# Half B's sums behind both uses of half A, layer norm's sums ahead of the projections, an earlier copy of output weights

### What does this kernel compute?

```python
h = rmsnorm(x, norm_mix_g[l]) * (1 + sc1) + sh1          # norm 0 of a layer's two
# layer 0: one projection to [a_lin | a_gate | b_in]
a = a_lin * sigmoid(a_gate)
a_conv = depthwise_causal_conv(ext_a, dw_a) + db_a       # 31 taps
a_out = silu(layernorm(a_conv, ln_g, ln_b))
b_out = einsum(pooled, w_pool) * pool_scale              # causal means over 2, 4, 8, 16 tokens
y = concatenate([a_out, b_out]) @ w_out
# layer 1: one projection to [Bg | Cg | xt]
y = (bg * depthwise_causal_conv(cg * xt, dw_c)) @ w_out  # 3 taps
x = x + g1 * y
h = rmsnorm(x, norm_ffn_g[l]) * (1 + sc2) + sh2
x = x + g2 * peer(h, ...)     # queries, two key scores, top 16, then 128 groups of U and V
```

### What does the change do?

Half B's sums move behind pair (1,0) on PE; ACT takes pair (1,0) ahead of its root and modulation, and DVE's counts follow. On PE the rows of ada slot 20 and turn 5 move ahead of the first pool products; the sums of layer norm and of its squares move ahead of the projections u0 and u1, and are no longer cut in two. On ACT `high(0, 1.0)` moves from behind the last pool take to right behind `take_rows(5)`, and turn 5 is taken ahead of all pool takes. On DVE `low(0, 1.0)` comes one step sooner, and the last pool read two steps sooner.

```diff
@@ first_slot, PE
-                    if (i, h) == (0, 0):
+                    if (i, h) == (1, 0):
                         half_sums(norm, 1, begin("dve"))
@@ layer 0, PE
+                    ada_rows(20)
+                    ada_turn(5)
                     pe.wait_ge(pool_in, 16)
                     pe.wait_ge(pooled, 1)
                     for g in range(KA - 1):
                         pool_branch(g)
-                    ada_rows(20)
-                    ada_turn(5)
                     ada_rows(21)
                     pool_branch(KA - 1)
                     ada_rows(22)
...
                     u_sum, u_sq, u0, u1 = (begin("dve") for _ in range(4))
+                    column_sums(u_sum, CONV, range(KA), KA, conv_ready, 1, EA_PAD).then_inc(mm_done, 1)
+                    column_sums(u_sq, SQ, range(KA), KA, sq_ready, KD + 1).then_inc(mm_done, 1)
                     pe.wait_ge(turn_read, TURNS)
                     split_ready(0)
                     pe.wait_ge(dve_read, 1 + KA)
-                    column_sums(u_sum, CONV, range(KA // 2), KA, conv_ready, 1, EA_PAD)
                     project(u0, 0, 0, range(KA, KD), True, False)
                     project(u1, 1, 0, range(KA, KD), True, False)
-                    column_sums(u_sum, CONV, range(KA // 2, KA), KA, conv_ready, 1, EA_PAD).then_inc(mm_done, 1)
-                    column_sums(u_sq, SQ, range(KA), KA, sq_ready, KD + 1).then_inc(mm_done, 1)
                     split_ready(1)
@@ layer 0, ACT
                     take_rows(5)
-                    for g in range(KA - 1):
+                    high(0, 1.0)
+                    take_turn(5)
+                    for g in range(KA):
                         take_pool(g)
-                    take_turn(5)
-                    take_pool(KA - 1)
-                    high(0, 1.0)
                     take_rows(6)
@@ norm 1, ACT
                     take_in_pair(0, 0)
+                    take_in_pair(1, 0)
                     modulate_half(1, 1)
                     high(1, U_SCALE)
-                    for i, h in ((1, 0), (0, 1), (1, 1)):
+                    for i, h in ((0, 1), (1, 1)):
@@ norms 0 and 2, ACT
                 take_pair(0, 0)
+                take_pair(1, 0)
                 modulate_half(2 * l, 1)
-                take_pair(1, 0)
@@ norm 1, DVE (later: KD - 1 becomes KD - 2)
-                    w.take("act")
+                    w.take("act", 2)
                     half_norm(1, 1, lambda s, k: HM[1][:, s, k, COLS[1]])
@@ the taps, DVE
-                        if n in (54, 60):
+                        if n in (54, 58):
...
-                        if n == 57:
+                        if n == 56:
                             low(0, 1.0)
```

More of the change, by code:

```diff
@@ L1583, in _ @@
                 else:
-                    w.take("act", KD - 1)
+                    w.take("act", KD - 2)
                     wide = T + EC_PAD
@@ L1654, in _ @@
                 low(1, U_SCALE)
-                w.take("act", 2 * NQ)
+                w.take("act", 2 * NQ - 1)
                 def find(best, index, scores_of, n):
```

### What did one profiled run look like?

One profiled execution on the slowest core, in us unless ns is written; L12 is line 12 of the kernel. 1 busy time (PEld: TensorE's weight loads), 2 busy tenths in 40 slices (PEclk: granted clock), 3 DMA queues, 4 the chain that ended last, 5 costly groups with the idle time before them and its releaser, 6 DMA issues.

```text
span 3654.5 us, 72966 instructions
## 1 busy us (share of the span) xinstructions
PE 3591.3 (98%) x31812; PEld 3011.9 (82%) x31812; DVE 2617.5 (72%) x4106; ACT 1013.7 (28%) x929; POOL 11.9 (0%) x34
## 2 busy tenths in 40 slices
PE   8789999999999999999999999999999999999998
PEld 5478888888888888888888888888888888888887
DVE  5979556556656888888865795565666488888887
ACT  3143333343342111111132433333343311111111
POOL 0000000000000000000000000000000000000000
PEclk9899999999999999999999999999999999999999
DMA  9822346364567455444423224464564765545551
GB/s 372 350 96 80 125 167 213 142 219 156 199 198 312 190 198 201 193 189 189 153 93 103 96 82 165 165 211 151 189 214 169 264 250 196 195 189 194 200 197 37
DMA packets 201131, 667.25 MB, mean 183 GB/s; under 512 B 11985, under 2 KB 157537, under 8 KB 157665
## 3 DMA queue, kind: packets, MB, share of 16 engines
q1 hardware_dynamic: 195504, 663.68, 48.8%
q10 hardware_dynamic: 5392, 0.56, 0.1%
q0 software_dynamic: 32, 0.01, 0.0%
HBM read 514.72 MB, written 149.49 MB: 182 GB/s over the span
## 4 chain that ended last, share of the span: by engine, by line
PE 91%; DVE 5%; DMA 2%; ACT 1%; issue 1%; SPq 0%; DVEq 0%; ACTq 0%
PE PS L771 38%; PE PS L815 38%; PE PS L630 5%; PE PS L801 3%; PE PS L737 2%; PE PS L618 1%; PE PS L680 1%; PE PS L711 1%; DVE ring L1391 1%; DMA ring<-whole_w 1%; PE PS L834 1%; ACT ring L1004 1%; DVE H L1367 0%; DMA arena<-gates_dram 0%; DMA arena<-whole_w 0%
## 5 line engine op out<-in xcount | busy, mean ns | idle before, releaser
L771 PE MATMUL PS<-X,ring 128*128 128x272 f16 x12288 | 1436.9, 279 | 2.4 <-ACT arena L1190 2.4
L815 PE MATMUL PS<-arena,ring 128*128 128x272 f16 x11904 | 1379.2, 279 | 2.2 <-DVE ring L1391 1.1
L771 PEld LDWEIGHTS PS<-X,ring 128*128 128x128 f16 x12288 | 1198.9, 98 | 221.1 <-issue 2.8
L815 PEld LDWEIGHTS PS<-arena,ring 128*128 128x128 f16 x11904 | 1164.6, 98 | 216.8 <-issue 2.8
L1391 DVE SCALAR_TENSOR_TENSOR ring<-ring 128x4096 f16<-128x4096 f32 x148 | 654.7, 4423 | 544.9 <-ACT ring L1004 536.4
L1004 ACT ACTIVATE ring<-ring 128x4096 f16<-128x4096 f32 x148 | 535.1, 3615 | 1174.2 <-PE PS L815 1137.5
L1803 DVE TENSOR_TENSOR ACC<-PS,ACC 128x544 f32<-128x544 f32 x496 | 351.4, 719 | 204.1 <-PE PS L815 204.1
L1216 ACT ACTIVATE H<-PS 128x544 f32<-128x544 f32 x256 | 159.7, 624 | 975.9 <-PE PS L771 975.9
L1793 DVE TENSOR_TENSOR arena<-arena 128x544 f32<-128x544 f32 x256 | 292.7, 1143 | 44.9 <-DMA arena<-act_dram 44.9
L1797 DVE TENSOR_TENSOR arena<-arena 128x544 f16<-128x544 f32 x256 | 185.8, 726 | 8.7
L737 PE MATMUL PS<-X,ring 128*128 128x272 f16 x1152 | 139.0, 281 | 3.9 <-DVE ring L1391 3.9
(11 more groups left out here) (177 smaller groups left out, 1779.0 us busy)
## 6 DMA issues: line engine op xcount, KB each, us to landing
ring<-U SPq DMA_DIRECT2D x64, 2048.0 KB, 10.6
ring<-V SPq DMA_DIRECT2D x64, 2048.0 KB, 7.8
act_dram<-H SPq DMA_DIRECT2D x64, 1088.0 KB, 5.0
gates_dram<-ACC SPq DMA_DIRECT2D x68, 1024.0 KB, 5.5
arena<-gates_dram SPq DMA_DIRECT2D x32, 2176.0 KB, 9.4
arena<-act_dram SPq DMA_DIRECT2D x64, 1088.0 KB, 5.0
ring<-split_w SPq DMA_DIRECT2D x17, 2048.0 KB, 7.8
arena<-whole_w SPq DMA_DIRECT2D x11, 2048.0 KB, 12.1
```

The lines of the kernel that those rows point to most:

```text
L771: mm = pe.matmul(ps_halves(u)[:, half, :], parts[lane][:, pu, k * 512 + j * P:k * 512 + (j + 1) * P], H16[:, k, half, ph, :], start=(k == ...
L815: mm = pe.matmul(ps_halves(u)[:, half, :], parts[lane][:, pv, j * D + c * P:j * D + (c + 1) * P], WT[:, grp, pw, j, half * HALF:(half + 1) ...
```

### How fast was the old version?

| | |
|---|---|
| median of 3 runs | 3655.35 us (3654.51 to 3655.46) |
| profiled execution, its time | 3656.29 us |
| its span, first to last instruction | 3654.5 us |
| mean granted TensorE clock | 0.993 |
| PE busy | 3591.3 us (98%) |
| DVE busy | 2617.5 us (72%) |
| ACT busy | 1013.7 us (28%) |
| bytes read / written in HBM | 514.72 / 149.49 MB |

### What did the forecast say?

PE, busy 98% of the span, was taken as the bound. Norms 15.0 plus clock 4.5 less layer norm and copy 8.0 made 11.5 us slower: 3655.35 + 11.5 = 3666.9 us, range for 8 in 10 3658 to 3675.

### What happened to the run time?

The edit hardly moved the run time (+0.31%).

The changed kernel takes 3666.48 us (median of 10 runs, 3665.43 to 3669.11) against 3655.4 (10 runs, 3653.71 to 3659.43): the ratio is 1.0031, interval 1.0023 to 1.0039, so it is 11 us slower and clear of the 0.2% that can be told from no change. The prediction was 3666.9 us. The profiled execution took 3667.74 us, its span 3666.0, 11.5 more than before.

What follows compares the result with a forecast made beforehand.

Steps and rivals of the forecast that it cites:

- nothing is left to cover the chain: Norm 0, before half B: with pair (1,0) ahead of the sums, PE waits 1.19 + 5.57, some 6.7 us.
- The shift itself: Norms 0, 1 and 2: half B starts later by 5.57, 3.9 and 5.57 us, 15.0 us in all.
- The clock: Behind the three new waits: PE restarts at the low clock, 1.5 us each, 4.5 in all, between 0 and 7.2.
- the row from 169.40 to 172.20: Clock term: another low stretch said to show 2.8 us from start to end, part of such stretches falling into the wait.
- Layer norm and the copy: Layer 0's convolution end and layer norm: earlier copy and sums first gain 8.0 us, ends 10.0 and some 4.
- The step on DVE: End of layer 0's convolution: the 4.26 us wait before `low(0, 1.0)` goes, and the last tap ends at 182.0.
- the one on the root: Layer norm of layer 0: the root comes at 192.2, the first split at 202.7.
- my mean between 4.5 and 8.0: Layer norm's squared sums: 4.51 us at full clock, hidden, or 8.0 at the lower, 2.4 us late; a mean was taken.
- One end of my range: Layer norm, low end: squared sums and half the projections after at the lower clock, PE resumes near 206, gain some 4.
- 1: Norms and layer norm: full clock cost, little layer norm gain; 15.0 + 7.2 - 4 = 18.2 slower, 3673.6 us; chance 0.17.
- 2: After the queries: PE's waits there, 6.3 us, give the shifts back; 5.2 us slower, 3660.6 us; chance 0.09.
- rival 3: Norms 0 and 2: the store of X covers later sums; not slower, -2.6 us, 3652.8 us; chance 0.06.

Runs made afterwards that it cites:

- e1: Kernel before with only the norms' part: half B's sums behind both pairs of half A at norms 0, 1 and 2; 3675.22 us, ratio 1.0055.
- e2: Changed kernel with the norms' order put back, leaving the earlier copy and layer norm's sums first; 3646.55 us, ratio 0.9976.
- e6: Kernel before with half B's sums in the middle of pair (1,0), behind 4 of its 8 k, at norms 0, 1 and 2; 3663.68 us.
- e5: Changed kernel with 24 useless matmuls behind half B's sums at norms 0, 1 and 2, filling PE's waits; 3666.98 us, ratio 1.0028.
- e3: e2 with layer norm's sums cut in two again around u0 and u1, so only the earlier copy stays; 3651.31 us, ratio 0.9989.
- e4: e2 with the copy as before, so only layer norm's sums ahead of u0 and u1 stay; 3651.7 us, ratio 0.9989.
- e10: e5 with 7 more useless matmuls in PE's 1.97 us wait before the query weights, in both layers; 3663.9 us, ratio 1.0021.
- e9: e1 with the filling of e5, useless matmuls in PE's waits at the three norms; 3674.81 us, ratio 1.0052.
- e11: e2 with half B's sums inside pair (0,0) at norms 0 and 2, plus 7 useless matmuls before the query weights; 3645.2 us, ratio 0.9972.

### Why was the prediction right?

**The norms.** The step "nothing is left to cover the chain" is shown by e1, e2 and e6: the wait is 1.19, 3.77 and 6.56 us with the sums one, one and a half, and two pairs into the slot. The shift itself was 5.4, 3.8 and 5.4 us by the ledger less the slow restarts; 5.57, 3.9 and 5.57 were predicted. It is passed on whole, as said. The 0.2 us that are missing at norm 0 are a term that I gave nothing: before, ACT's weight copy and a take stood between DVE's reading of the sums and the root; now ACT is free, and from that reading to half B are 6.45 us (257.82 - 251.37) in place of 6.64.

**The clock.** This term was too small: 13.28, 14.16 and 13.15 us in place of 11.28 are 2.0, 2.9 and 1.9, together 6.7 us, where 4.5 was taken from a range of 0 to 7.2. The single restart of norm 1 lies above the 2.4 us that I had taken as the upper end for one. That the low clock makes these pairs slow, and not DVE's feeding them, is shown by e5: with the wait filled they run in 11.28 us while the splits come as before. The reason for taking less than 2.4 us each was a misreading: the row from 169.40 to 172.20 does not show a low stretch from start to end, since its clock is 0.50 throughout; the stretch begins before it and ends behind it.
**Layer norm and the copy.** 8.2 us by the ledger, 8.6 (5 to 12, by the interval) in e2, 8.0 predicted. The step on DVE is right (no wait before `low(0, 1.0)`, last tap at 181.75, 182.0 predicted), and so is the one on the root: 191.99, predicted 192.2. Two sizes in between were off and cancelled: the last chunk took 1.27 us, at the full clock (2.0 was taken), and the squared sums 7.23 us, longer than my mean between 4.5 and 8.0. That is this execution: in e2, with the same code there, the chunk took 2.34 us and the squared sums 6.43. PE's own work decides at the end, as forecast: it resumes without a gap. e3 and e4 show that the earlier copy gives some 5 us of it and the order of the sums some 3 by the profiles, nearly 4 and 3.5 by the medians. One end of my range was added up wrongly: with the squared sums at the lower clock and half of the projections after them too, my own prices give PE's resuming near 210 and not 206, so hardly any gain in place of 4.

**The sum.** +21.3 at the norms in place of 19.5, -8.2 in place of -8.0, and -1.7 that belongs to no edit: the low clock of one queries' product in the profiled execution of before. Without that last term the sum from the traces would be 13.1; the medians say 11.1, and where those 2 us go no run shows. So the closeness of 3666.9 to 3666.48 is partly luck of a microsecond or two: in the traces the clock's term was 2.2 us too small and the shifts 0.5 too large, and that product made up for the rest. Sign, size and places are not luck.

**Rivals.** 1 was right on the clock's cost. On layer norm it had the squared sums nearly right (7.23 us, where 8.0 is all of them at the low clock), but not what follows: the gain was 8.2 us and not 4. 2 and 3 fall by e1, whose 20.0 us leave no room for either. The chances have a slip: nearly all of rival 3's 0.06 is counted under "the same", and 0.05 is left for "faster" as well.

**What stays open.** Filling the waits restored the pace at the three norms in three kernels, 6.7 us, but the median fell by 2.6 us at best (e10 against the changed kernel), and by nothing that shows in e5 and e9. In the profiled executions part of the difference sits in front of the first V group: PE waits there 2.64, 2.90 and 2.62 us in the filled e5, e9 and e10, 1.67 in e11, and 1.1 to 1.2 in the nine kernels without any filling. The traces show where it comes from, though not why. DVE makes the low part of those weights only behind its products with the activations, which come back from `act_dram` in HBM, and it waits longer for that transfer: 24.2 to 24.5 us in e5, e9 and e10, 23.2 in e11, 22.3 to 22.8 in the nine. The changed kernel, then e5:

```profile
1119.67 1.15 DVE L1792 TENSOR_TENSOR arena<-arena 128x544 f32<-128x544 f32 x1 [22.50 <-DMA arena<-act_dram]
```

```profile
1120.64 1.15 DVE L1795 TENSOR_TENSOR arena<-arena 128x544 f32<-128x544 f32 x1 [24.20 <-DMA arena<-act_dram]
```

In layer 1 the same wait is 21.6 and 21.7 us in e5 and e9, shorter than in the nine (22.4 to 22.9). That the filling makes the transfer later is so not shown, and with one trace of each kernel the gap between 6.7 us and the medians stays open.

### What carries over to other kernels?

Where a long chain on other engines follows a short sum, put the sum as early as its inputs allow and keep independent work of the waiting engine behind it, not ahead of it: the order of two pieces of PE's work cost 5.4 us a time here at two norms though neither got longer. Look at both sides of a reordering: the same edit in layer norm, sums first and projections behind, gained 3 us. And count a new wait of PE with its restart: behind 6.6 us of waiting another 1.5 to 2.9 us were lost to work at the lower clock.

### What did the runs show of the hardware?

Waits of 2 us, in stretches where PE was otherwise busy, were sometimes followed by work at the low clock and mostly not. The wait of 1.97 us before the queries' product stands in both layers of eleven profiles (before, after, e1 to e9): the 48 matmuls behind it took 7.40 us three times (layer 0 of the kernel before, both layers of e5) and 5.73 us the other nineteen. After 3.77 us it was so at two of three norms in e6. Each such fall moves the time of one execution by some 1.5 to 1.7 us, and the runs of one kernel lie some microseconds apart (3653.71 to 3659.43 in the ten of before). So single profiles of kernels that differ by less than about 3 us, by my estimate from these figures, say little on the whole time and much on each place.
